# A mixture-of-experts layer: second matrix loaded in 8 KB runs, gathers that skip empty slots, and the gated product moved to GpSimd

**Profiler page.** The page is one execution under the profiler, slowest core; times in us unless marked ns, Lnnn a source line. Parts: engine busy times, 40 slices in busy tenths (PEclk is TensorE's granted clock), DMA queues, the critical chain, the costliest instruction groups (busy, mean ns, idle before and its releaser), DMA issues. The chain is left out here.

```text
span 1543.6 us, 20556 instructions
## 1 busy us (share of the span) xinstructions
PE 1423.2 (92%) x6453; PEld 1111.8 (72%) x6453; DVE 1290.4 (84%) x1105; ACT 974.0 (63%) x709; POOL 619.7 (40%) x359
## 2 busy tenths in 40 slices
PE   5999979909899999999999999999999999999980
PEld 3466548806688888888888888888888888888870
DVE  4433356363999999999999999999999999999994
ACT  2244650123777777777777777777777777777742
POOL 5100214133345544455544555444554445544111
PEclk9999999858899999999999999999999999999995
DMA  7211135436799999999999999999999999999914
GB/s 237 84 58 55 38 119 215 189 138 177 298 340 389 388 384 384 380 391 390 389 391 389 387 390 385 382 381 387 389 391 391 389 388 390 387 385 380 385 44 151
DMA packets 102982, 471.11 MB, mean 305 GB/s; under 512 B 9832, under 2 KB 24426, under 8 KB 70186
## 3 DMA queue, kind: packets, MB, share of 16 engines
q1 hardware_dynamic: 89904, 429.68, 70.4%
q0 software_dynamic: 9936, 36.18, 9.9%
q10 hardware_dynamic: 3114, 4.90, 1.1%
HBM read 444.44 MB, written 26.28 MB: 305 GB/s over the span
## 5 line engine op out<-in xcount | busy, mean ns | idle before, releaser
L1382 DVE TENSOR_TENSOR lo<-raw,hi 128x2048 fp32r<-128x2048 f32 x384 | 904.7, 2406 | 21.6 <-ACT hi L1204 21.5
L1204 ACT ACTIVATE hi<-raw 128x2048 fp32r<-128x2048 f32 x384 | 729.4, 1917 | 216.2 <-PE banks L1579 210.8
L1579 PE MATMUL banks<-hi,x_hi 128*128 128x512 f32 x1024 | 283.4, 399 | 9.3 <-DVE lo L1382 8.1
L1299 POOL TENSOR_SCALAR sel<-cst,rank_e 128x128 bf16<-128x128 f32 x132 | 211.5, 1616 | 184.5 <-issue 184.5
L1579 PE MATMUL banks<-lo,x_hi 128*128 128x512 f32 x1024 | 276.5, 392 | 0.0
L1579 PE MATMUL banks<-hi,x_lo 128*128 128x512 f32 x1024 | 275.3, 391 | 0.0
L1579 PEld LDWEIGHTS banks<-lo,x_hi 128*128 128x128 f32 x1024 | 193.9, 189 | 41.6
L1579 PEld LDWEIGHTS banks<-hi,x_lo 128*128 128x128 f32 x1024 | 193.3, 189 | 41.3
L1579 PEld LDWEIGHTS banks<-hi,x_hi 128*128 128x128 f32 x1024 | 189.2, 190 | 46.2 <-issue 9.0
L1318 POOL TENSOR_TENSOR glu_lin<-glu_lin,ye 128x1024 f32<-128x1024 f32 x32 | 77.0, 2407 | 300.3 <-DVE glu_lin L1428 300.3
L1579 PE MATMUL banks<-hi,a_hi 128*128 128x512 f32 x512 | 161.6, 397 | 4.9 <-DVE a_lo L1413 4.9
(11 more groups left out here) (261 smaller groups left out, 1294.1 us busy)
## 6 DMA issues: line engine op xcount, KB each, us to landing
raw<-in_w_exp_in SPq DMA_DIRECT2D x256, 1024.0 KB, 9.9
raw<-in_w_exp_out SPq DMA_DIRECT2D x128, 1024.0 KB, 10.3
raw<-in_w_in SPq DMA_DIRECT2D x9, 1024.0 KB, 8.1
raw<-in_w_out SPq DMA_DIRECT2D x4, 1024.0 KB, 5.1
x<-in_x SPq DMA_DIRECT2D x4, 512.0 KB, 6.4
h_dram<-x SPq DMA_DIRECT2D x4, 512.0 KB, 2.6
bias_in<-bias_dram SPq DMA_DIRECT2D x128, 3.0 KB
s<-acc_dram SPq DMA_DIRECT2D x4, 512.0 KB, 5.4
```

The lines of the kernel that those rows point to most:

```text
L1204: act.activation(hi[:, c0 % PARTS, :], raw[:, c0 % RAW, :], ACT.Copy).then_inc(hi_done, 1)
L1299: pool.tensor_scalar(sel[:, i, :], cst[:, C_IOTA:C_IOTA + SLOTS], rank_e[:, i:i + 1], None, ALU.is_equal)
L1382: dve.tensor_tensor(lo[:, c0 % PARTS, :], raw[:, c0 % RAW, :], hi[:, c0 % PARTS, :].bitcast(F32), ALU.subtract).then_inc(lo_done, 1)
L1579: last = pe.matmul(psum[:, bank + n, :], s[:, k, :], w[:, at:at + 512], start=(first and m == 0 and new), stop=(closes and m == steps - 1 ...
```

**Timings so far.**

| | before |
|---|---|
| median of 3 runs | 1540.63 us |
| profiled execution, its own time | 1545.58 us |
| its span | 1543.6 us |
| TensorE busy in the span | 1423.2 us (92%) |
| VectorE busy | 1290.4 us (84%) |
| ScalarE busy | 974.0 us (63%) |
| GpSimd busy | 619.7 us (40%) |
| moved by DMA | 471.11 MB, mean 305 GB/s |
| one expert in the middle of the loop, from one clip (1019.75) to the next (1054.97) | 35.22 us |

**Reference program.**

```python
def expert_block(args):                      # tok: the rows of one expert
    tok, e = args
    hb = x2[tok] @ w_exp_in[e] + b_exp_in[e]             # 1024 -> 2048
    x_glu, x_lin = hb[:, :D_EXPERT], hb[:, D_EXPERT:]
    x_glu = jnp.minimum(x_glu, SWIGLU_LIMIT)             # 7.0
    x_lin = jnp.clip(x_lin, -SWIGLU_LIMIT, SWIGLU_LIMIT)
    act = x_glu * jax.nn.sigmoid(SWIGLU_ALPHA * x_glu) * (x_lin + 1.0)
    return act @ w_exp_out[e] + b_exp_out[e]             # 1024 -> 1024
```

**Patch.** The second matrix of an expert is read so that partition p holds rows 8p to 8p+7: a chunk of two rows per partition is one run of 8 KB instead of two of 4 KB. So that the activation's transposed order fits, the clip reads PSUM with a stride of 8 and writes runs of 64 elements. Slots without a token get a row number past the end, and the gather leaves those rows out; `xg` is set to zero once, before the first gather. A fourth row of ones in the bias matmul adds one to the linear half, the clip's bounds become 1 - 7 and 1 + 7, and the fused VectorE instruction (add one, then multiply) is replaced by a product on GpSimd ahead of the one that was there. The first load of the bias waits for the memset that sets the ones. A cut of the diff:

```diff
...
@@ -1122,6 +1122,13 @@
         MAIN = EXP_CHUNKS * E
+        def by_run(v):
+            return v.rearrange("p (k a j) -> p a k j", k=KD, a=2)
+        def of_run(v):
+            return v.rearrange("p a (j k) -> p a k j", k=KD)
         def begins(e):
@@ -1143,7 +1150,12 @@
                     return t["w_exp_in"][e, P * c:P * c + P, :]
                 def second_matrix(e, c):
-                    return t["w_exp_out"][e, 2 * P * c:2 * P * c + 2 * P, :].rearrange("(k p) n -> p k n", p=P)
+                    return t["w_exp_out"][e, :, :].rearrange("(p k) n -> p k n", p=P)[:, 2 * c:2 * c + 2, :]
+                def pairs(e, c):
+                    whole = t["w_exp_out"][bass.ds(e, 1), :, :].rearrange("a r n -> (a r) n")
+                    return whole.rearrange("(p k) n -> p k n", p=P)[:, 2 * c:2 * c + 2, :]
                 def rows(w, e, r0, n):
                     return w[bass.ds(e, 1), r0:r0 + n, :].rearrange("a r n -> (a r) n")
@@ -1157,17 +1169,17 @@
                         src = bias_dram[bass.ds(e, 1), n, :, :].rearrange("a m c -> (a m) c")
                         sp.dma_start(bias_in[32 * n:32 * n + 3, :], src).then_inc(bias_in_ready, 16)
-                bias(0, 0)
                 for i in range(NT):
                     sp.dma_start(b_out[E * i:E * i + E, :], t["b_exp_out"]).then_inc(b_out_in, 16)
+                sp.wait_ge(plus_one_set, 1)
+                bias(0, 0)
                 half = RAW - IN_CHUNKS
                 with sp.Fori(1, E - 1) as i:
                     for c in range(half, IN_CHUNKS):
                         load(rows(t["w_exp_in"], i, P * c, P), i - 1, begins(1) + c)
                     for c in range(OUT_CHUNKS):
-                        src = rows(t["w_exp_out"], i - 1, 2 * P * c, 2 * P).rearrange("(k p) n -> p k n", p=P)
-                        load(src, i - 1, begins(1) + IN_CHUNKS + c)
+                        load(pairs(i - 1, c), i - 1, begins(1) + IN_CHUNKS + c)
                     for c in range(half):
                         load(rows(t["w_exp_in"], i + 1, P * c, P), i - 1, begins(2) + c)
                     bias(i, i)
@@ -1188,9 +1200,7 @@
                             if c < IN_CHUNKS:
                                 load(rows(t["w_exp_in"], e, P * c, P), n, MAIN + c)
                             else:
-                                k = c - IN_CHUNKS
-                                src = rows(t["w_exp_out"], e, 2 * P * k, 2 * P).rearrange("(k p) n -> p k n", p=P)
-                                load(src, n, MAIN + c)
+                                load(pairs(e, c - IN_CHUNKS), n, MAIN + c)
                     sp.wait_ge(scattered, 16 * (E + OVER))
                     sp.nop()
@@ -1308,11 +1318,15 @@
                         pool.wait_ge(xT_ready, v)
                         held()
                     pool.indirect_dma_start(xg[:, :], None, h1_dram,
-                                            bass.IndirectOffsetOnAxis(ap=src_row[:, 0:1], axis=0)).then_inc(gathered, 16)
+                                            bass.IndirectOffsetOnAxis(ap=src_row[:, 0:1], axis=0), bounds_check=SEQ - 1,
+                                            oob_is_err=False).then_inc(gathered, 16)
                 def swiglu(v):
                     pool.wait_ge(lin_ready, v + 1)
+                    held()
+                    pool.tensor_tensor(lin, lin, glu, ALU.mult)
+                    pool.drain()
                     pool.wait_ge(sig_ready, v + 1)
                     held()
                     pool.tensor_tensor(lin, lin, sig[:, :], ALU.mult).then_inc(act_ready, 1)
@@ -1331,6 +1345,7 @@
                 pool.wait_ge(acc_out, 16 * (NT + 1))
                 pool.tensor_copy(tok[:, :, :], cst[:, C_TOK:C_TOK + NT * PICKED].rearrange("p (i c) -> p i c", i=NT))
                 pool.drain()
+                pool.memset(xg[:, :], 0.0)
                 pick(None, 0)
                 gather(0)
                 pool.memset(one_row[:, :], 1.0).then_inc(one_ready, 1)
@@ -1393,11 +1408,11 @@
                     dve.tensor_reduce(got[:, :], psum[:, 4, 0:PICKED].rearrange("p (a b) -> p a b", b=3), AX.X, ALU.add)
                     dve.tensor_copy(moving[:, :, :], slot[:, 0:BEHIND, :])
                     dve.drain()
-                    dve.tensor_copy(src_row[:, :], got[:, 0:1])
                     dve.tensor_scalar(slot_f[:, 0:1], got[:, 1:2], cst[:, C_NEG_DUMP:C_NEG_DUMP + 1],
                                       cst[:, C_DUMP:C_DUMP + 1], ALU.mult, ALU.add)
                     dve.drain()
                     dve.tensor_copy(slot[:, 1:BEHIND + 1, :], moving[:, :, :])
+                    dve.tensor_tensor(src_row[:, :], slot_f[:, 0:1], got[:, 0:1], ALU.add)
                     dve.tensor_tensor(slot[:, 0, 0:1], slot_f[:, 0:1], got[:, 0:1], ALU.add)
                     dve.tensor_copy(slot[:, 0, 1:2], got[:, 2:3])
                     dve.drain()
@@ -1418,14 +1433,9 @@
                     dve.wait_ge(hidden_ready, v + 1)
                     if is_first(v):
                         dve.wait_ge(offer_out, 16 * NT)
-                    dve.tensor_scalar(glu.rearrange("p (a n) -> p a n", a=2), psum[:, 0:2, :], SW_LIMIT, None,
-                                      ALU.min).then_inc(glu_ready, 1)
-                    dve.tensor_scalar(lin.rearrange("p (a n) -> p a n", a=2), psum[:, 2:4, :], SW_LIMIT, -SW_LIMIT,
-                                      ALU.min, ALU.max)
-                def swiglu(v):
-                    dve.drain()
-                    dve.scalar_tensor_tensor(lin, lin, 1.0, glu, ALU.add, ALU.mult).then_inc(lin_ready, 1)
+                    dve.tensor_scalar(by_run(glu), of_run(psum[:, 0:2, :]), SW_LIMIT, None, ALU.min).then_inc(glu_ready, 1)
+                    dve.tensor_scalar(by_run(lin), of_run(psum[:, 2:4, :]), 1.0 + SW_LIMIT, 1.0 - SW_LIMIT, ALU.min,
+                                      ALU.max).then_inc(lin_ready, 1)
                 def over_list():
@@ -1472,6 +1482,8 @@
                     dve.drain()
                     dve.memset(ov_base[:, OVER:OVER + 1], 0.0).then_inc(over_ready, 1)
+                dve.memset(bias_in[0:64, :], 0.0)
+                dve.memset(bias_in[64:P, :], 1.0).then_inc(plus_one_set, 1)
                 dve.memset(dst_row[:, :], 0)
                 dve.memset(slot[:, :, :], 0.0)
                 dve.drain()
@@ -1485,7 +1497,6 @@
                         slots(2)
                     if q == IN_CHUNKS:
                         clip(0)
-                        swiglu(0)
                         x_part(1)
                     part(0, q)
                 def step(i, last=False):
@@ -1499,7 +1510,6 @@
                     for c in range(IN_CHUNKS + AHEAD, EXP_CHUNKS + AHEAD):
                         part(i - 1, begins(1) + c)
                         if c == IN_CHUNKS + AHEAD:
-                            swiglu(i)
                             x_part(i + 1)
                     a_part(i)
@@ -1603,7 +1612,7 @@
                     if is_first(v):
                         pe.wait_ge(one_ready, 1)
                     for n in range(4):
-                        r = slice(32 * n, 32 * n + 3)
+                        r = slice(32 * n, 32 * n + 4)
                         last = pe.matmul(psum[:, n, :], one_row[r, :], bias_in[r, :], start=False, stop=True)
                     last.then_inc(hidden_ready, 1)
...
```

More of the change, by code:

```diff
@@ L1108, in hybrid_layer @@
         slots_ready, gathered = sem("slots_ready"), sem("gathered")
-        bias_in_ready, one_ready = sem("bias_in_ready"), sem("one_ready")
+        bias_in_ready, one_ready, plus_one_set = sem("bias_in_ready"), sem("one_ready"), sem("plus_one_set")
         b_out_in, gateT_ready, gateT_copied = sem("b_out_in"), sem("gateT_ready"), sem("gateT_copied")
@@ L1523, in _ @@
                         clip(E + n)
-                        swiglu(E + n)
                         a_part(E + n)
```

**Forecast.** TensorE was taken to set the expert loop's pace, VectorE a hair behind. VectorE's added work less 0.3 us spare gave 1.0 us per expert, 31 us over 31 experts, hence 1571 us, range 1530 to 1603.

**After the run.** Run time went up by 2.2%.

| | before | after |
|---|---|---|
| median of 6 runs | 1539.56 us | 1574.30 us (1570.6 to 1576.31) |
| ratio to before | | 1.0224, 95% interval 1.0208 to 1.0239 |
| profiled execution: own time, span | 1545.58, 1543.6 us | 1576.31, 1574.6 us |
| TensorE, VectorE, GpSimd busy | 1423.2, 1290.4, 619.7 us | 1427.1, 1312.3, 762.3 us |
| one expert, from clip to clip | 35.22 us | 36.36 us (1036.55 to 1072.91) |

What follows compares the result with a forecast made beforehand.

Steps and rivals of the forecast that it cites:

- Loads and gathers are off the path: Expert loop: weights arrive early enough, so longer runs and shorter gathers relieve the DMA queues and take nothing off the path.
- A product on GpSimd makes VectorE's subtractions stand still: Low-part subtractions: VectorE's two-input SBUF work all but stands still during GpSimd's product, 1.4 us of 1.57 us overlap.
- VectorE gains 0.3 to 2.3 us of work per expert: Behind the clip: two GpSimd products hold VectorE up 2.8 to 4.8 us, against 1.4 before, less 1.14 saved.
- That work, less a spare 0.3 us, is what the expert grows by: Each expert: VectorE's added work beyond its 0.3 us spare lengthens the period by 0 to 2 us, taken as 1.0.
- the prediction's own sum: Per expert: VectorE's added work less its spare 0.3 us gives the period's growth, multiplied over 31 experts.
- The way to a faster kernel, products falling beside VectorE's work on PSUM: Expert loop: VectorE gets ahead, the 4.94 us wait before the last second product shrinks; some 10 us, 1530 us; chance 0.18.
- The memset ahead of the loop may add 1 us: Ahead of the expert loop: setting the gather tile to zero may add about 1 us.

**Why the time came out as predicted, and which step failed.**

The main cause: GpSimd's two products and VectorE's subtractions, which make the low parts of the weights, take turns, so the activation was ready 1.2 us after TensorE came for it, and TensorE waited about 1.1 us in each expert (over 21 experts, 0.97 us by its matmuls and 1.36 by its weight loads). One expert grew from 35.22 to 36.36 us, the kernel from 1539.56 to 1574.30 us. With the product put back on VectorE and all else as changed it took 1540.35 us; with the product moved and nothing else changed, 1574.65.

- *Loads and gathers are off the path: right.* Fewer and longer packets (86598 for 102982) and 9 MB less to move, together with the strided clip and the row of ones, came out at a ratio of 0.9999 (0.9986 to 1.0013) to the kernel before once the product was back on VectorE. The median time from issue to landing of a second-matrix load fell from 10.3 to 8.8 us, and between 700 and 1460 us no engine shows a wait for a load, before or after. The new loads alone do not make that fall: it was 9.7 us with the product back on VectorE, and 9.2 with the old loads and the product moved.
- *A product on GpSimd makes VectorE's subtractions stand still: right, and half of the matter.* It was read from three subtractions that took 8.12 us where others take 2.25 each. The prediction put both products at 2.41 us and let only VectorE pay. But the first product now began behind a subtraction that was already running, and then GpSimd was the one to stand: its two products took 4.29 and 4.15 us.
- *VectorE gains 0.3 to 2.3 us of work per expert: right in size.* Its busy time went from 158.53 to 156.98 us per 160; in one expert that is from 34.9 (158.53 / 160 x 35.22) to 35.7 us (156.98 / 160 x 36.36), 0.8 more.
- *That work, less a spare 0.3 us, is what the expert grows by: this step failed.* In the kernel after, VectorE waits 0.4 us per expert for ScalarE. With half of one subtraction per expert left out (1.1 us of its work) in the middle of the first matrix, the time stayed at 1574.67 us; with half left out of the one subtraction that GpSimd's first product waits for, it was 1542.08. The period was set by when GpSimd's second product ended. With the 0.8 us by which VectorE's work did grow, the prediction's own sum would give 0.5 us per expert, some 15 us in all instead of 34.7. That the forecast of 1571 us lies 3 us from the result was luck: two sizes agree, not two causes.
- *The way to a faster kernel, products falling beside VectorE's work on PSUM: did not happen in the order as changed.* Only the low part of the gathered rows was there, in the middle of GpSimd's first product. It was then moved in front of the subtraction behind the clip, with half a subtraction in the middle of the first matrix left out as well: GpSimd's first product ran in 2.42 us and the kernel took 1557.26 us, 17.4 less than with that half left out alone. What was left was a wait of TensorE for the subtraction that stood behind GpSimd's second product; with that one halved too the time was 1538.18 us. The 4.94 us that TensorE waited before the last expert's second matrix product went only to 4.54 in the changed kernel.
- *The memset ahead of the loop may add 1 us: it did not show.* The first gathered rows were transposed at 342.54 us against 342.78 before.

What could have been read beforehand from the trace of the kernel before: the clip's end, the subtraction right behind it, and the 1.5 us by which GpSimd's product was early for TensorE. A turn-taking pair has to be laid out in order, for both engines, up to the instruction that a third one waits for.

Left open: whether the order with the low part of the gathered rows first would gain without the halved subtractions, which leave work out, was not tried. Nor was it shown how much of its remaining loss comes from the subtraction held up 2.2 us and how much from the 0.9 us in which VectorE waits for ScalarE in that order.

**What to carry to other kernels.**

Before work goes from VectorE to GpSimd, look at what VectorE runs right then: next to its subtractions with two operands in SBUF the two engines took turns here, and both records grew (2.41 to 4.29 us, 2.28 to 4.46). The cost was then not the sum of work but the delay of one result, so lay out the turns to the point where the bounding engine waits. Where a wait is suspected, cut the same amount of work once inside and once outside the chain that leads to it: 1542 against 1575 us settled it here.

**What the runs showed of the hardware.**

- The record of a GpSimd product includes the time it stands: 2.42 us undisturbed, 3.22 behind a half subtraction, 4.29 behind a whole one. So a longer mean in the profile need not be a slower instruction.
- With subtractions queued back to back on VectorE, a waiting GpSimd product came in after the one that was running, not after all of them: the two alternated, one instruction each (subtractions of 2.28, 3.38 and 4.46 us with products of 4.29 and 4.15 between them).
- GpSimd's small copies stand in the same way: in the changed kernel the one of `tok` (128x12) took 0.20 us at 345 us, where VectorE ran no subtraction, and 1.84 in the loop at 923 us, where two ran back to back.
- VectorE's clip of 1024 columns took 1.21 us reading PSUM in order and 1.21 us with a stride of 8 elements.
